# Filter generator moved ahead of the tokens, skip term as bf16 rows, second spectrum inside the convolution

## What was changed

On the odd cores `FRONT` is reordered: the sine layers and the first taps stand ahead of all tokens and of the first modulation block, the second taps come early, and S5 is taken out of the list: its matmuls are issued in `conv` between the first and the second channel block, with its casts. The skip row, one fp32 matmul of one row, becomes three bf16 matmuls of one row, and VectorE splits the row into the three bf16 parts. The casts of both spectra move from VectorE to ScalarE. The second filter's taps get buffers of their own. VectorE copies transposed tokens out of PSUM one `FRONT` item later. On all cores small loads are reordered, w2 has a semaphore of its own, vector A is turned after the first sine layer, and the products behind lambda are spread out.

```diff
@@ -350,8 +350,11 @@
                 delta = RV(30720, [512], F32)
                 f1, f2 = RV(16384, [512], F32), RV(22528, [512], F32)
                 fa, fb = RV(49664, [2, 512], BF16), RV(55808, [2, 512], BF16)
-                FRONT = [("S", 0), ("M", 0), ("S", 1), ("X", 0), ("S", 2), ("X", 2), ("S", 3), ("M", 1), ("X", 4), ("S", 4),
-                         ("X", 6), ("S", 5), ("M", 2), ("M", 3), ("H", 0)]
+                FRONT = [("S", 0), ("S", 1), ("S", 2), ("X", 0), ("M", 0), ("S", 4), ("X", 2), ("X", 4), ("M", 1), ("X", 6),
+                         ("S", 3), ("M", 2), ("M", 3), ("H", 0)]
+                skip3 = ybuf[0:1, 0:3, :]
+                skip_r = ybuf[0:1, 4:6, :].rearrange("p a b -> p (a b)").bitcast(F32)
+                taps = [(fa, fb), [ybuf[:, 6 + i, :].rearrange("p (a b) -> p a b", a=2) for i in range(2)]]
                 Yp = RV(24576, [4, 4 * 512], BF16).rearrange("p r (s c) -> p r s c", s=4)
                 Xp = [[RV(40960 + b * 4096 + c * 2048, [2, 512], BF16) for c in range(2)] for b in range(2)]
                 prod = [RV(49152 + i * 2048, [2, 512], BF16) for i in range(4)]
...
@@ -785,8 +793,10 @@
                             *done("filt_pe", ("P", 0, 0)))
                         bank_of["filt", "P", 0, 0] = 0
                         bank_free[0] = [("filt_dve", ("P", 0, 0, 0))]
+                        setup_a()
                     elif k == 1:
                         claim(1)
+                        pe.wait_ge("ld_w2", "all")
                         pe.wait_ge("filt_act", ("P", 0, 0))
                         te.matmul(pb[1][0:64, 0:LP], w2s[0:64, :], h1[0:64, 0:LP], start=True, stop=True).then_inc(
                             *done("filt_pe", ("P", 1, 0)))
@@ -807,19 +817,21 @@
                     else:
                         o = k // 2 - 1
                         pe.wait_ge("filt_dve", ("fab", o))
-                        pe.wait_ge("ld_skip", "all")
+                        pe.wait_ge("set_dve", "skip")
                         pe.wait_ge("set_dve", "ones")
                         pe.wait_ge("ld_tab", "all")
                         for r in range(4):
                             b = 4 + r
                             claim(b)
                             for kk in range(2):
-                                mm = te.matmul(pb[b], FfP[:, kk, r * 128:(r + 1) * 128], (fa, fb)[r % 2][:, kk, :],
+                                mm = te.matmul(pb[b], FfP[:, kk, r * 128:(r + 1) * 128], taps[o][r % 2][:, kk, :],
                                                start=(kk == 0), stop=(kk == 1 and r % 2 == 1))
                             if r % 2 == 0:
-                                mm = te.matmul(pb[b], ones_f[0:1, :], skiprow[:, o, :], start=False, stop=True)
+                                for i in range(3):
+                                    mm = te.matmul(pb[b], ones_b[0:1, :], skip3[:, i, o * 512:(o + 1) * 512],
+                                                   start=False, stop=(i == 2))
                             mm.then_inc(*done("filt_pe", ("k", o, r)))
-                            bank_free[b] = [("filt_dve", ("k", o, r))]
+                            bank_free[b] = [("filt_act", ("k", o, r))]
 
                 def late_mods(j, b):
 
@@ -850,6 +862,8 @@
                         wb, n = weights()
                         for c2 in range(2):
                             cc = blk * 2 + c2
+                            if g == "P" and cc == 1:
+                                filter_step(5)
                             for tb in range(2):
                                 b = pp.next()
                                 claim(b)
@@ -1230,13 +1244,13 @@
                 setup()
                 if role == "latents":
                     filt("S")
-                    lam()
                     front_s()
                 else:
                     front_p()
-                    lam()
                 for g in groups:
                     conv(g)
+                    if g == groups[0]:
+                        lam()
                     (fft_s if g == "S" else fft_p)(g)
                     proj(g, 0)
                     if g == "S":
@@ -1412,19 +1426,20 @@
                         *done(f"ring{n % 3}", n, 16))
 
                 def setup():
-                    sy.dma_start(out=vrow[0][:], in_=d_vecA).then_inc(*done("ld_va", "all", 16))
                     sy.dma_start(out=ident_f[:], in_=d_identf).then_inc(*done("ld_id", "f", 16))
                     sy.dma_start(out=vrow[1][:], in_=d_vecB).then_inc(*done("ld_vb", "all", 16))
-                    sy.dma_start(out=lamrow[:], in_=d_lam).then_inc(*done("ld_lam", "all", 16))
-                    for t, d in ((w1s[:], d_w1), (w2s[:], d_w2),
-                                 (zp[0:33, 0:LS if role == "latents" else LP], d_zpos["S" if role == "latents" else "P"])):
+                    for t, d in ((zp[0:33, 0:LS if role == "latents" else LP], d_zpos["S" if role == "latents" else "P"]),
+                                 (w1s[:], d_w1)):
                         sy.dma_start(out=t, in_=d).then_inc(*done("ld_hy", "all", 16))
+                    sy.dma_start(out=vrow[0][:], in_=d_vecA).then_inc(*done("ld_va", "all", 16))
+                    sy.dma_start(out=w2s[:], in_=d_w2).then_inc(*done("ld_w2", "all", 16))
                     if role == "latents":
                         sy.dma_start(out=w3f, in_=d_w3.rearrange("k (o d c) -> k o d c", o=2, d=2)).then_inc(
                             *done("ld_w3f", "all", 16))
                     sy.dma_start(out=skiprow, in_=d_skip.rearrange("(one o) c -> one o c", one=1)).then_inc(
                         *done("ld_skip", "all", 16))
                     sy.dma_start(out=delta, in_=d_delta.partition_broadcast(128)).then_inc(*done("ld_dl", "all", 16))
+                    sy.dma_start(out=lamrow[:], in_=d_lam).then_inc(*done("ld_lam", "all", 16))
                     for t, d in ((ident_b, d_identb), (perm_b, d_perm))[:2 if role == "latents" else 1]:
                         sy.dma_start(out=t[:], in_=d).then_inc(*done("ld_idb", "all", 16))
                     if role == "latents":
@@ -1525,8 +1540,15 @@
                     act.wait_ge("set_dve", "vA")
                     ac.activation(sc[:, :, 0], vA[:, 72:80], AF.Silu).then_inc(*done("set_act"))
                     ac.activation(sc[:, :, 1], vA[:, 80:88], AF.Silu).then_inc(*done("set_act", "sc"))
+
+                def lam_exp():
                     act.wait_ge("set_dve", "lamsum")
                     ac.activation(lamt[:, 2:4], lamt[:, 0:2], AF.Exp).then_inc(*done("set_act", "lamexp"))
+
+                def spectrum(o):
+                    for r in range(4):
+                        act.wait_ge("filt_pe", ("k", o, r))
+                        ac.copy(Kspec[:, o, r, :], pb[4 + r]).then_inc(*done("filt_act", ("k", o, r)))
 
                 def late_mod(j):
                     l, blk = LATE_MOD[j]
@@ -1578,12 +1600,17 @@
                         raw = []
                         if what == "S" and k < 2:
                             sine(g, k, 0)
+                            if k == 0:
+                                setup()
                             if k == 1:
                                 act.wait_ge("ld_dl", "all")
                                 act.wait_ge("set_dve", "vB")
                                 for kt in range(2):
                                     ac.activation(wins[:, kt, :], delta, AF.Exp, scale=vB[:, 28 + kt:29 + kt]).then_inc(
                                         *done("filt_act", ("win", kt)))
+                                lam_exp()
+                        elif what == "S" and k == 3:
+                            spectrum(0)
                         elif what == "T":
                             act.wait_ge("ld_dl", "all")
                             act.wait_ge("set_dve", "vB")
@@ -1675,6 +1702,8 @@
                     nsb = max(1, 512 // hy.seglen)
                     ncol = 512 // nsb
                     for cc in range(16):
+                        if g == "P" and cc == 1:
+                            spectrum(1)
                         if g == "P" and cc >= 8:
                             if cc == 8:
                                 for t in range(8):
...
@@ -1912,10 +1943,28 @@
                     ve.memset(small[:], 1.0).then_inc(*done("set_dve"))
                     ve.memset(ones_b[:], 1.0).then_inc(*done("set_dve"))
                     ve.memset(epsc[:], EPS).then_inc(*done("set_dve", "ones"))
+                    dve.wait_ge("set_pe", "vB")
+                    ve.tensor_copy(vB[:], pb[3][:, 0:128]).then_inc(*done("set_dve", "vB"))
+                    dve.wait_ge("set_dve", "vB")
+
+                def setup_a():
                     dve.wait_ge("set_pe", "vA")
                     ve.tensor_copy(vA[:], pb[2][:, 0:128]).then_inc(*done("set_dve", "vA"))
-                    dve.wait_ge("set_pe", "vB")
```

(58 more changed lines are left out.)

## The computation

```python
def adaln_in(x, g, mod):
    shift, scale, gate = jnp.split(mod[:, None, :], 3, axis=-1)
    return rms_norm(x, g) * (1 + scale) + shift, gate

def hyena_filters(length, w1, b1, freq, w2, b2, w3):
    ...
    hid = jnp.sin(fr * (z @ w1 + b1))
    hid = jnp.sin(fr * (hid @ w2 + b2))
    filt = (hid @ w3).reshape(length, HY_ORDER, 2, HY_CH)
    window = jnp.exp(-t * deltas[None, :])
    return filt * window[:, None, None, :]

def bidir_long_conv(z, k_fwd, k_bwd, skip):
    kc = jnp.concatenate([k_fwd, jnp.zeros_like(k_fwd[:1]), k_bwd[:0:-1]], axis=0)
    spec = jnp.fft.rfft(z32, n=2 * length, axis=1) * jnp.fft.rfft(kc, axis=0)[None]
    y = jnp.fft.irfft(spec, n=2 * length, axis=1)[:, :length]
    return y + z32 * skip

# even layer, x is 32 x 256 x 1024 (prompts) and 4 x 1024 x 1024 (latents)
h, gate = adaln_in(x, norm_g[0], silu(cond) @ w_mod[0] + b_mod[0])
hy_u, hy_g, q, k, v, df_g = split(h @ w_in)
u = short_conv(hy_u, conv_w, conv_b)          # then two long convolutions, o = 0, 1
lam = exp(sum(lq1 * lk1)) - exp(sum(lq2 * lk2)) + lam_init   # for differential attention
```

## Where the time went without the edit

| | before |
|---|---|
| time, median of 3 | 841.66 us |
| profiled execution | 840.24 us |
| its span, slowest core (core 1, prompts) | 838.8 us |
| spans of the prompts' cores 1, 3, 5, 7 | 838.8, 836.8, 830.4, 835.8 us |
| spans of the latents' cores 0, 2, 4, 6 | 817.0, 821.0, 821.8, 814.3 us |
| PE, DVE, ACT, POOL busy, core 1 | 84%, 58%, 52%, 17% |
| granted TensorE clock, core 1 | 0.969 |

### Its profile

How to read it: one execution, slowest core, us unless ns; L and a number is a source line. 1 busy time by engine, 2 the same in 40 slices (tenths; PEclk the granted TensorE clock), 3 DMA queues, 4 the chain that set the end, 5 groups by cost and what they waited for, 6 DMA issues and landing times.

```text
span 838.8 us, 14582 instructions; the slowest of 8 cores (814.3 to 838.8 us)
## 1 busy us (share of the span) xinstructions
PE 700.7 (84%) x4848; PEld 399.8 (48%) x4848; DVE 486.5 (58%) x920; ACT 438.9 (52%) x922; POOL 138.4 (17%) x108
## 2 busy tenths in 40 slices
PE   1269999997786988999988859889898989898883
PEld 0134444465634654444567336635644554553451
DVE  1564766783327985758753258843543663570575
ACT  2703579431355856554522368569545538844542
POOL 3000020120022421201210044202005411010000
PEclk9999999998997999999999979999998999999998
DMA  8991993689725007665889260039734006594012
GB/s 175 244 147 36 192 161 40 78 103 167 151 58 77 3 1 97 76 79 76 100 130 151 74 101 2 1 54 165 147 67 51 1 2 79 88 187 152 26 77 103
DMA packets 102363, 77.98 MB, mean 93 GB/s; under 512 B 3753, under 2 KB 97611, under 8 KB 102284
## 3 DMA queue, kind: packets, MB, share of 16 engines
q0 software_dynamic: 82240, 45.88, 43.3%
q1 hardware_dynamic: 20044, 31.10, 11.0%
HBM read 101.87 MB, written 20.97 MB: 146 GB/s over the span
## 4 chain that ended last, share of the span: by engine, by line
PE 51%; DVE 20%; ACT 11%; DMA 9%; issue 8%; DVEq 0%; ACTq 0%; POOLq 0%; POOL 0%; SPq 0%
PE pball L992 13%; PE pball L858 11%; PE pball L1211 10%; PE pball L1081 4%; DVE sb_region L2181 4%; DMA ndk<-sb_ring 4%; DVE sb_x L2544 3%; DMA ndv<-sb_ring 2%; ACT sb_region L1768 2%; DVE sb_region L2184 2%; ACT sb_region L1771 2%; DMA sb_x<-w_mod 2%; PE pball L1113 2%; PE pball L699 2%; PE pball L1167 1%
## 5 line engine op out<-in xcount | busy, mean ns | idle before, releaser
L1840 ACT ACTIVATE sb_region<-pball 128x1024 bf16<-128x1024 f32 x64 | 63.6, 1019 | 42.0 <-PE pball L1113 41.9
L992 PE MATMUL pball<-sb_hT,sb_wbuf 128*128 128x512 bf16 x320 | 74.0, 385 | 1.4 <-DVE sb_gate_bc L2525 1.4
L992 PE MATMUL pball<-sb_region,sb_wbuf 128*128 128x512 bf16 x320 | 74.1, 385 | 0.0
L1831 ACT COPY sb_ring<-pball 128x256 f32<-128x256 f32 x80 | 29.2, 372 | 76.6 <-DMA ndv<-sb_ring 21.9
L1211 PE MATMUL pball<-sb_wide,sb_ybuf 128*128 128x256 bf16 (+1 forms) x256 | 48.1, 332 | 10.9 <-DVE sb_x L2544 9.7
L992 PEld LDWEIGHTS pball<-sb_hT,sb_wbuf 128*128 128x128 bf16 x320 | 30.9, 99 | 38.7 <-issue 4.6
L992 PEld LDWEIGHTS pball<-sb_region,sb_wbuf 128*128 128x128 bf16 x320 | 31.0, 99 | 36.8 <-issue 2.7
L2095 DVE SCALAR_TENSOR_TENSOR sb_region<-sb_region,sb_vA 128x1024 f32<-128x1024 f32 x24 | 30.8, 1285 | 30.3 <-ACT sb_region L1700 30.3
L2450 DVE COPY sb_small<-pball 128x6 f32<-128x6 f32 x32 | 5.0, 157 | 74.5 <-PE pball L1167 74.5
L1167 PE MATMUL pball<-sb_region 128*128 128x130 bf16 x512 | 39.6, 236 | 9.9 <-DVE sb_ring L2472 9.7
L1646 ACT ACTIVATE sb_ring<-sb_x 128x1024 bf16<-128x1024 f32 (+1 forms) x32 | 33.1, 1035 | 27.9 <-DVE sb_x L2544 27.9
(11 more groups left out here) (208 smaller groups left out, 1523.3 us busy)
## 6 DMA issues: line engine op xcount, KB each, us to landing
sb_wbuf<-ev_w_in POOLq DMA_DIRECT2D x20, 512.0 KB, 8.5
sb_x<-xp SPq DMA_DIRECT2D x16, 512.0 KB, 8.4
y_p<-sb_x SPq DMA_DIRECT2D x16, 512.0 KB, 3.1
sb_wbuf<-od_w_in POOLq DMA_DIRECT2D x14, 512.0 KB, 7.3
sb_ring<-ev_w_in POOLq DMA_DIRECT2D x12, 512.0 KB, 8.8
sb_x<-w_mod POOLq DMA_DIRECT2D x4, 1024.0 KB, 34.5
sb_modw<-w_mod POOLq DMA_DIRECT2D x8, 512.0 KB, 6.3
sb_ring<-w_mod POOLq DMA_DIRECT2D x8, 512.0 KB, 7.4
```

What stands on the lines that cost most here:

```text
L992: mm = te.matmul(pb[b], wb[:, kc, c2 * 128:(c2 + 1) * 128], HT(*a.tag)[:, kc, tb * 512:(tb + 1) * 512], start=(kc == 0), stop=(kc == 7))
L1840: ac.activation(E[i % 8], pball[:, b * 512:(b + 2) * 512], AF.Exp, scale=a.scale).then_inc(*done("att_act", (a.tag, "E", i)))
```

## On the chip

Change in run time: -0.66%.

| | before | after |
|---|---|---|
| time, median | 841.29 us (11 runs) | 835.91 us (11 runs) |
| ratio to before, 95% interval | | 0.9934 [0.9913, 0.9955] |
| profiled execution, its longest span | 840.24, 838.8 us | 833.93, 831.5 us |
| spans of cores 1, 3, 5, 7 (prompts) | 838.8, 836.8, 830.4, 835.8 | 830.7, 830.1, 829.8, 831.5 us |
| convolution starts on cores 1, 3, 5, 7 | 73.09, 64.96, 70.98, 69.26 | 57.09, 57.06, 57.05, 57.23 us |

The last row is worked out from the spans that the runs list (22 runs of the kernel before, 10 after; the standard errors are 0.4 and 0.7 us). One of the eleven executions of the changed kernel, at 850.44 us, showed a lower clock on one die and stands neither in the ratio nor in the mean spans.

The account below looks back on a forecast made before the run. The odd cores, which hold the prompts, were taken to set the time. An 18 us earlier convolution start less 4 us of delay was put at 13.5 us net: core 1 at 825 us, time 828 us, range 823 to 835.

Parts of the forecast that it names:

- Faster: Whole kernel: a time lower by over 0.5%, chance 0.93, against 0.05 for within 0.5% and 0.02 for slower.
- The start of the convolution: Opening on core 1: convolution starts at about 56 us, not 73.09; savings of 19 us, cut to 18 by the weights' landing.
- The second spectrum was to cost 4 us inside the convolution: Ahead of the second channel block: 14 matmuls, at most 6.6 us, and four ScalarE casts of about 0.6; 4 us taken as delay.
- That all later work follows the start, with nothing lost but that delay,: After the opening on the odd cores: the earlier start carries through, less 4 us of delay, for a net 13.5 us.
- Core 1 was put at 825 us and the time 3 us above it: End of the kernel: core 1 at 825 us, just above the barely touched even cores, and the time 828 us.
- The feared way to the other side: Even start lost, input weights later, TensorE clocked lower: whole gain given back, time 846 us; slower had chance 0.02.

## Afterwards

### Why the prediction was right in direction and wrong in size

The forecast was 828 us and a range of 823 to 835; the kernel took 835.91 us, 5.4 us less than before where 13.5 were expected. Faster was right. All numbers below but those of the kernels' times are of the prompts' cores, which set the time.

- **The main cause of the gain** is the earlier start of the first convolution. It begins at 57.1 us on all four cores, where the opening of before lets it begin at 70.2 us (mean of twelve cores in three traces, 65.0 to 73.1). With the second spectrum put back in the opening it begins at 62.2 us in the mean, so 8.0 us are the rest of the change to the opening and 5.1 us the moved spectrum.
- **The start of the convolution, forecast for about 56 us where it had been 73.1**, is the largest term that was mis-sized. The end, 57.1 us, was nearly right. The beginning was read from one core of one execution, and it was the latest of twelve. The gain is 13.1 us, not 17. In the opening of before the start depends on when the first modulation weights land (their matmuls start at 16.6 to 18.9 us, on that core at 18.9) and on whether TensorE reaches its higher speed in the spectra. Where it stays at the lower one, the start comes 54.2 us after those matmuls, elsewhere 47.5 to 51.2. The fp32 row takes 1.22 us on core 3 of the kernel before and 2.07 on core 1.
- **The second spectrum was to cost 4 us inside the convolution**: right, it costs 3.3 us. The first two bias steps of ScalarE stand 7.39 us apart, 4.14 before. That the move is a net gain is less sure than its two terms: with the spectrum back in the opening the mean span is 1.4 us longer, with a standard error of 1.2.
- **That all later work follows the start, with nothing lost but that delay,** is the step that failed. The change also moves lambda's three products, its matmul and its copy to between the convolution and the spectra, and the prediction has no term for them. They form a chain over VectorE, TensorE and VectorE which the spectra's matmuls stand behind in order. TensorE's gap grows from a mean of 1.9 us to 3.2. On core 7 the granted clock is 0.56 in the stretch that begins with that gap's end, and sixteen matmuls take 6.55 us and not 3.61; in the mean of the four cores they take 5.5 and not 4.0. With lambda alone put back ahead of the convolution the mean span falls by 3.4 us (standard error 0.8) and the kernel takes 832.15 us; with lambda alone moved in the kernel before, the mean span grows by 1.8 us (0.8) and that kernel slows to 844.05 us from 841.28, ratio 1.0036 [1.0007, 1.0065]. The size is known only between these two. The gap also varies by itself: with lambda ahead of the convolution it was 1.53 to 3.05 us, and on 7 cores of 16 the sixteen matmuls started 306 ns apart or more and not 216; with lambda behind it that was so on 12 of 12. In the mean of these 28 cores lambda costs 2.0 us, 1.0 in the gap and 1.0 in the matmuls.
- The sum is then 13.1 - 3.3 less 1.8 to 3.4, which is 6.4 to 8.0 us; the mean span fell by 5.7 (835.8 to 830.1). The rest is not accounted for. Between the first traces of the two kernels alone, 12.5 us of earlier start less 3.5 in the convolution, 1.3 in the gap and 1.5 in the sixteen matmuls leave the second group's first input matmul 6.1 us earlier.
- **Core 1 was put at 825 us and the time 3 us above it.** The part of the time that lies outside the longest span grew from 1.6 or 1.7 to 3.5 us. The order of the small loads and the added semaphore do not cause it: with either alone it stays at 1.4 to 1.5 us; nor does lambda's move, with which alone it is 1.7. What does is open. Against it, the spans scatter less: the slowest core lies 2.6 us above the cores' mean and not 3.5, which fits the opening, which ends within 0.2 us on all four.
- The feared way to the other side, later weights or a lower clock over the whole kernel, did not come: the weights land at 54.9 us (55.1 before), and the mean granted clock of the four prompts' cores is 0.960 against 0.957 in the two profiles.
- With the new order of the small loads alone in the kernel before, the mean span was 838.7 us against 836.7 of the kernel before measured beside it, while the ratio of the times, 0.9992 [0.996, 1.0024], shows no loss. Whether that order costs anything in the changed kernel is open.

### What to carry to other kernels

When small operations are moved off a busy place, look at what stands behind them in the order of the engine that they now hold up: the chain behind lambda, whose steps on VectorE take 0.14 us each, cost 1.8 to 3.4 us because it fell into a gap that TensorE had already, and drew it out; behind the longer gap the next matmuls ran at the lower clock, at least in part, on all twelve cores seen. Read a stage's start on every core and in more than one trace before a difference is taken from it; the opening of the kernel before ended anywhere from 65.0 to 73.1 us. Where a part of the opening is moved into a later stage, price it there too: of the 5.1 us that the moved spectrum gave, 3.3 came back as delay.

### What the runs showed of the hardware

- Behind the gap at the end of the convolution, sixteen matmuls of 512 columns started 216 ns apart on the nine cores where it was 1.53 to 1.96 us, and 306 to 411 ns apart in the mean on the nineteen where it was 2.13 to 3.70 us (seven traces, four prompts' cores each).
- In the opening the granted-clock column does not tell the two levels apart. For 42 to 50 us it reads 1.00 on core 1 of the kernel before, where matmuls of 512 columns start 0.43 us apart, as at 1.2 GHz, and 0.64 on core 3:

```profile
42.00:50.00 8.00, 8.00 (x40) 2.48 (x39) 3.13 (x5) 0.00 (x0) 0.00 (x0) 1.00 1.16 153
```

```profile
42.00:50.00 8.00, 6.84 (x60) 3.58 (x58) 6.42 (x12) 0.00 (x0) 0.00 (x0) 0.64 1.17 156
```

  The trace of core 1 has no clock record before 76.25 us. The durations decide there: the fp32 row takes 2.07 us on core 1 and 1.12 to 1.22 on core 3, whose column reads less.
- One opening of the same program took 65.0 us on one core and 73.1 on another, in one execution, with the same instructions. The first modulation matmuls start at 16.85 and 18.88 us there, which is 2.0 us of the difference; the rest lies behind them, where one core's TensorE reached its higher speed and the other's did not. The spectra put back in the changed kernel show it again, 58.15 against 63.91 us.
